# A hybrid decoder layer: another order of the seven products of a gate/up quad, and of the loads and sums where w_down begins

## The diff under test

It reorders the first three products of a quad: piece 0 now takes `raw[:, 0]`, piece 1 the sum `raw_e`, piece 2 `raw[:, 1]` (before: `raw[:, 1]`, `raw[:, 0]`, `raw_e`), with the operands and banks to match, `sum1` ahead of the gate convolution, and `sum2` behind piece 1. Where w_down begins, the form slots and the order of the form loads differ, the loads no longer wait for the first weights, the first weight load waits for one more piece, its sums 1 and 3 go from VectorE to GpSimd, and `down_lo(3)` stands behind the gate multiplications. The new convolution states are transposed, staged and stored in visits 0 and 1 (before: 2 to 4), forms 9 to 11 are loaded in visit 2 (before: 3 to 5), and rounds 1 to 3 of the last pair's activations are made and stored in visits 2, 4 and 6 (before: 25, 27 and 29).

```diff
@@ -53,7 +53,6 @@
     CHUNKS = ((0, 3), (3, 3), (6, 4), (10, 4), (14, 4), (18, 4))
     X2_CHUNK = 2
-    LATE_ROUNDS = {25: 1, 27: 2, 29: 3}
     JM = 4
@@ -173,7 +172,7 @@
         stage_b = sb("stage_b", [P, 2, 2, HALF], F32R, at=h_at + 2 * FORM + 12288)
         SLOT = JM * 2 * HALF * 4
-        slots = [sb(f"form{n}", [P, JM, 2, HALF], F32R, at=h_at + n * SLOT) for n in (2, 3, 0, 1, 9, 10, 8, 7, 6, 4, 5, 11)]
+        slots = [sb(f"form{n}", [P, JM, 2, HALF], F32R, at=h_at + n * SLOT) for n in (0, 1, 2, 3, 9, 10, 8, 7, 6, 4, 5, 11)]
         down0 = sb("down0", [P, JM, 2, 2, P], at=raw_at)
@@ -366,7 +365,7 @@
 
 
-            return (raw[:, 1], raw[:, 0], raw_e[:, :, :], raw_e[:, :, :], raw[:, 1], raw_d[:, :, :], raw[:, 0])[t]
+            return (raw[:, 0], raw_e[:, :, :], raw[:, 1], raw_e[:, :, :], raw[:, 1], raw_d[:, :, :], raw[:, 0])[t]
 
@@ -477,10 +476,9 @@
                 f0, n, g = visit(v)
                     sp.wait_ge(stage_b_out, 16 * (PAIRS - 2))
-                    sp.wait_ge(sum_done, 4 * (FT - STD) - 1)
-                elif v == 1:
-                    sp.wait_ge(form_landed[1], 16)
-                sp.wait_ge(lo_ready, N_LAST + 4 if v == 0 else D0 if v == 1 else D0 + NQ * (v - 1))
+                    sp.wait_ge(lo_ready, N_LAST + 5)
+                else:
+                    sp.wait_ge(lo_ready, D0 + NQ * (v - 1))
                 sp.dma_start(down_buf(v)[:, 0:n].rearrange("p j e n c -> p (j e) (n c)"),
@@ -694,7 +692,6 @@
                 pool.wait_ge(down_landed[v % 2], 16 * (v // 2 + 1))
                     pool.wait_ge(piece_done, D0)
-                    pool.wait_ge(s13_ready, 2)
                 g.tensor_tensor(down_sum(v), down_form(v, 6), down_form(v, 5), ALU.add).then_inc(s13_ready, 1)
@@ -712,14 +709,24 @@
 
             pool.wait_ge(stage_b_out, 16 * 2)
-            for k, n in ((0, 1), (1, 1), (2, 2), (3, 2), (4, 3), (5, 4), (6, 3)):
-                if k == 4:
-                    pool.wait_ge(down_landed[0], 16)
+            for k, n in ((0, 1), (1, 1), (4, 2), (6, 2), (2, 3), (3, 3), (5, 4)):
                 load_form(k, piece_done, N_LAST + n)
             store_act(PAIRS - 1, 0)
+            sums13(0)
             rows_ffn(FT - 1)
                 ch, gv = v // VISITS, v % VISITS
+                if v == 1:
+                    pool.wait_ge(rows_staged, 1)
+                    g.dma_start(new_ffn_prompt[0, 0].rearrange("r (t c) -> (r t) c", c=P), ffn_stage[0:2 * FT, 0, :]).then_inc(rows_out, 16)
...
+                if v == 2:
+                    pool.wait_ge(rows_out, 5 * 16)
+                    g.memset(facc[:, :], 0.0).then_inc(facc_done, 1)
                 if ch == X2_CHUNK + 1:
@@ -731,17 +738,6 @@
                     snap_add(v, 1, p5_snap, 2 * gv + 1, 1)
                     sums13(v + 1)
-                if v == 4:
-                    pool.wait_ge(rows_staged, 1)
...
-                if v == 5:
-                    pool.wait_ge(rows_out, 5 * 16)
-                    g.memset(facc[:, :], 0.0).then_inc(facc_done, 1)
                 if v >= VISITS:
@@ -751,10 +747,12 @@
                 if v == 1:
                         load_form(k, piece_done, N_LAST + 5)
-                elif 3 <= v <= 5:
-                    load_form(v + 6, lo_ready, D0 + 2 * NQ)
-                if v in LATE_ROUNDS:
-                    store_act(PAIRS - 1, LATE_ROUNDS[v])
+                if v == 2:
+                    for k in (9, 10):
+                        load_form(k, lo_ready, D0 + 2 * NQ)
+                    load_form(11, piece_done, N_LAST + 4)
+                if v in (2, 4, 6):
+                    store_act(PAIRS - 1, v // 2)
                 if 1 <= ch < len(CHUNKS) - 1 and gv < 5:
@@ -1034,12 +1032,14 @@
                 n = first_piece(i, u) + t
                 act.wait_ge(piece_done, n - 3)
-                if t < 2:
-                    act.wait_ge(raw_landed[1 - t], a_landed(i, u))
+                if t == 0:
+                    act.wait_ge(raw_landed[0], a_landed(i, u))
+                elif t == 2:
+                    act.wait_ge(raw_landed[1], a_landed(i, u))
                 elif t == 5:
                 else:
-                    act.wait_ge(sum_done, sums(i, u, {2: 1, 3: 2, 4: 3, 6: 4}[t]))
+                    act.wait_ge(sum_done, sums(i, u, {1: 1, 3: 2, 4: 3, 6: 4}[t]))
                 a.activation(w_hi[:, c], quad_form(t), ACT.Copy).then_inc(hi_ready, 1)
@@ -1102,13 +1102,13 @@
                 form_hi(i, u, 3)
                     silu(q - 1)
-                act.wait_ge(piece_done, n + 2)
+                act.wait_ge(piece_done, n + 1)
                 act.wait_ge(z_ready, q + HEADS)
                     act_hi(j, 1)
-                act.wait_ge(piece_done, n + 3)
+                act.wait_ge(piece_done, n + 2)
                 if u % 2 == 0:
@@ -1186,10 +1186,10 @@
                 down_hi(m + 5)
                 bank_snap(v, 2, 3, bank_a, u2_snap)
-                if v == 2:
+                if v == 0:
                     rows_stage()
-                if v in LATE_ROUNDS:
-                    act_hi(PAIRS - 1, LATE_ROUNDS[v])
+                elif v in (2, 4, 6):
+                    act_hi(PAIRS - 1, v // 2)
                 more = v + 1 < VISITS * len(CHUNKS)
@@ -1574,15 +1574,15 @@
 
 
+                dve.wait_ge(lo_ready, first_piece(i, u) + 2)
+                v.tensor_tensor(raw_e[:, :, :], raw_e[:, :, :], raw[:, 0], ALU.subtract).then_inc(sum_done, 1)
+
+            def sum3(i, u):
+                dve.wait_ge(sum_done, sums(i, u, 2))
+                v.tensor_tensor(raw[:, 0], raw[:, 0], raw_c[:, :, :], ALU.subtract).then_inc(sum_done, 1)
+
+            def sum4(i, u):
                 dve.wait_ge(lo_ready, first_piece(i, u) + 3)
-                v.tensor_tensor(raw_e[:, :, :], raw_e[:, :, :], raw[:, 0], ALU.subtract).then_inc(sum_done, 1)
-
-            def sum3(i, u):
-                dve.wait_ge(sum_done, sums(i, u, 3))
-                v.tensor_tensor(raw[:, 0], raw[:, 0], raw_c[:, :, :], ALU.subtract).then_inc(sum_done, 1)
-
-            def sum4(i, u):
-                dve.wait_ge(sum_done, sums(i, u, 2))
                 v.tensor_tensor(raw[:, 1], raw[:, 1], raw_e[:, :, :], ALU.subtract).then_inc(sum_done, 1)
@@ -1596,6 +1596,7 @@
                 gate_conv(q)
                     form_lo(1, 0, 1)
+                    sum2(1, 0)
                 if q == 1:
@@ -1618,7 +1619,6 @@
                     split2_lo(n + 6, 2)
                     form_lo(1, 0, 2)
-                    sum2(1, 0)
                 act_lo(q // 2, q % 2)
@@ -1679,7 +1679,7 @@
                     act_lo(j, 1)
                 form_lo(i, u, 5)
-                dve.wait_ge(piece_done, n + 2)
+                dve.wait_ge(piece_done, n + 3)
                 dve.wait_ge(s1_done, q - (STD - 1))
@@ -1691,10 +1691,8 @@
                 v.tensor_tensor(zpad[:, 2 + HALF:2 + SEQ], ps[:, b + 1, 0:m], snap[:, 0:m], ALU.add)
                                 ALU.add).then_inc(z_ready, 1)
-                if last:
-                    dve.wait_ge(down_landed[0], 16)
-                    v.tensor_tensor(down_sum(0), down_form(0, 6), down_form(0, 5), ALU.add).then_inc(s13_ready, 1)
-                    v.tensor_tensor(down_form(0, 6), down_form(0, 0), down_form(0, 6), ALU.subtract).then_inc(s13_ready, 1)
+                if not last:
+                    sum1(*nxt)
                 gate_conv(q)
@@ -1704,10 +1702,9 @@
                     down_s4(0)
                     form_lo(*nxt, 0)
-                    sum1(*nxt)
                     form_lo(*nxt, 1)
+                    sum2(*nxt)
                     form_lo(*nxt, 2)
-                    sum2(*nxt)
                     sum4(*nxt)
@@ -1737,9 +1734,9 @@
                 quad(FT // 4 - 1, u, last=u == 3)
             c21(FT - 1, 4)
-            down_lo(3)
             times_gate(FT - 1, PAIRS - 1, 1)
             act_t32(PAIRS - 1)
+            down_lo(3)
 
@@ -1803,9 +1800,9 @@
                 if vi + 1 < NV:
                     down_s4(vi + 1)
-                if vi in LATE_ROUNDS:
-                    act_lo(PAIRS - 1, LATE_ROUNDS[vi])
-                    if LATE_ROUNDS[vi] == 1:
+                if vi in (2, 4, 6):
+                    act_lo(PAIRS - 1, vi // 2)
+                    if vi == 2:
                         act_t4(PAIRS - 1)
@@ -2093,10 +2090,10 @@
 
 
-                if t in (0, 1, 4):
-                    return hq[:, {0: 1, 1: 0, 4: 3}[t], part, j, :]
-                if t in (2, 3):
-                    return tq[:, t - 2, part, j, :]
+                if t in (0, 2, 4):
+                    return hq[:, (0, 1, 3)[t // 2], part, j, :]
+                if t in (1, 3):
+                    return tq[:, t // 2, part, j, :]
                 if t == 6:
@@ -2121,11 +2118,11 @@
                     pe.wait_ge(act_prod, STD - 1 + u)
                     pe.wait_ge(quad_read, q - (STD + 1))
-                product(i, u, 0, b + 2, True, True)
-                product(i, u, 1, b, True, False)
```

(28 more changed lines are left out.)

## The program it belongs to

```python
def layer(x, mix_prev, ffn_prev, norm_mix_g, w_in, sgu_norm_g, w_s, b_s,
          conv_mix_w, conv_mix_b, out_norm_a_g, out_norm_b_g, w_out,
          norm_ffn_g, w_gate, w_up, conv_ffn_w, conv_ffn_b, w_down):
    h = rmsnorm(x, norm_mix_g)
    p = h @ w_in
    o1, o2, o3, o4 = A_WIDTH, 2 * A_WIDTH, 2 * A_WIDTH + B_WIDTH, 2 * A_WIDTH + 2 * B_WIDTH
    u = jax.nn.gelu(p[..., :o1])
    v = rmsnorm(jax.nn.gelu(p[..., o1:o2]), sgu_norm_g)
    bg, cg, xb = p[..., o2:o3], p[..., o3:o4], p[..., o4:]
    y_a = u * chunk_sgu(v, w_s, b_s)
    zc, new_mix = causal_dwconv(cg * xb, mix_prev, conv_mix_w, conv_mix_b)
    y_b = bg * zc
    y = jnp.concatenate([group_rmsnorm(y_a, out_norm_a_g, A_HEADS),
                         group_rmsnorm(y_b, out_norm_b_g, B_GROUPS)], axis=-1)
    x = x + y @ w_out
    h = rmsnorm(x, norm_ffn_g)
    gate, new_ffn = causal_dwconv(h @ w_gate, ffn_prev, conv_ffn_w, conv_ffn_b)
    x = x + (jax.nn.silu(gate) * (h @ w_up)) @ w_down
    return x, new_mix, new_ffn, v
```

## Where the time went without the edit

| | |
|---|---|
| median of 3 runs | 2329.38 us (2325.8 to 2331.65) |
| profiled execution | 2325.8 us, span 2324.1 us |
| mean granted TensorE clock | 0.992 |
| TensorE matmul busy (weight load) | 2269.7 us, 98% (2255.4 us, 97%) |
| VectorE busy | 1692.8 us, 73% |
| ScalarE busy | 973.3 us, 42% |
| GpSimd busy | 545.1 us, 23% |
| HBM read, written | 258.32 MB, 60.31 MB |

### One profiled run, no edit

One profiled execution on the slowest core, in us unless ns is written; L12 is line 12 of the kernel. 1 busy time (PEld: TensorE's weight loads), 2 busy tenths in 40 slices (PEclk: granted clock), 3 DMA queues, 4 the chain that ended last, 5 costly groups with the idle time before them and its releaser, 6 DMA issues. The chain is left out here.

```text
span 2324.1 us, 43971 instructions
## 1 busy us (share of the span) xinstructions
PE 2269.7 (98%) x16978; PEld 2255.4 (97%) x16978; DVE 1692.8 (73%) x2283; ACT 973.3 (42%) x1469; POOL 545.1 (23%) x639
## 2 busy tenths in 40 slices
PE   7999999999999899999999999999999999999995
PEld 7999999999999899999999999999999999999995
DVE  6347745455422676888888888888888899898896
ACT  6224322223111344445444544444544554444454
POOL 2310000000222101111111111111112366656685
PEclk9999999999999999999999999999999999999998
DMA  7322232323533244454443444435446657755522
GB/s 244 100 78 63 74 92 73 90 72 105 169 107 106 66 137 122 128 160 132 135 150 128 154 130 142 148 119 163 129 138 221 209 198 243 230 198 194 185 78 100
DMA packets 368937, 320.09 MB, mean 138 GB/s; under 512 B 8649, under 2 KB 348740, under 8 KB 363073
## 3 DMA queue, kind: packets, MB, share of 16 engines
q1 hardware_dynamic: 346320, 203.98, 29.9%
q0 software_dynamic: 22512, 114.69, 13.3%
HBM read 258.32 MB, written 60.31 MB: 137 GB/s over the span
## 5 line engine op out<-in xcount | busy, mean ns | idle before, releaser
L1830 PE MATMUL ps<-h_hi,w_hi 128*128 128x288 f32 x1792 | 531.8, 297 | 2.2 <-issue 2.0
L1832 PE MATMUL ps<-h_hi,w_lo 128*128 128x288 f32 x1792 | 528.1, 295 | 0.0
L1831 PE MATMUL ps<-h_lo,w_hi 128*128 128x288 f32 x1792 | 528.1, 295 | 0.0
L2170 PE MATMUL ps<-form,dw_hi 128*128 128x288 f32 x1232 | 367.5, 298 | 12.4 <-DVE dw_lo L1718 10.9
L2171 PE MATMUL ps<-form,dw_hi 128*128 128x288 f32 x1232 | 363.0, 295 | 0.0
L2172 PE MATMUL ps<-form,dw_lo 128*128 128x288 f32 x1232 | 362.3, 294 | 0.0
L1830 PEld LDWEIGHTS ps<-h_hi,w_hi 128*128 128x128 f32 x1792 | 336.6, 188 | 3.5 <-issue 2.7
L1831 PEld LDWEIGHTS ps<-h_lo,w_hi 128*128 128x128 f32 x1792 | 336.6, 188 | 0.0
L1832 PEld LDWEIGHTS ps<-h_hi,w_lo 128*128 128x128 f32 x1792 | 336.5, 188 | 0.0
L1223 DVE TENSOR_TENSOR w_lo<-raw,w_hi 128x1024 fp32r<-128x1024 f32 x128 | 162.8, 1301 | 205.8 <-ACT w_hi L787 205.7
L1718 DVE TENSOR_TENSOR dw_lo<-down,dw_hi 128x512 fp32r<-128x512 f32 (+1 forms) x282 | 264.1, 950 | 47.1 <-ACT dw_hi L801 44.6
(11 more groups left out here) (289 smaller groups left out, 5178.7 us busy)
## 6 DMA issues: line engine op xcount, KB each, us to landing
raw<-in_w_gate_dram SPq DMA_DIRECT2D x88, 512.0 KB, 4.6
raw<-in_w_in_dram SPq DMA_DIRECT2D x80, 512.0 KB, 4.5
down<-in_w_down_dram SPq DMA_DIRECT2D x32, 1024.0 KB, 5.6
form<-act_scratch POOLq DMA_DIRECT2D x28, 1152.0 KB, 8.0
act_scratch<-stage POOLq DMA_DIRECT2D x46, 576.0 KB, 4.5
raw_c<-in_w_up_dram SPq DMA_DIRECT2D x40, 512.0 KB, 3.8
raw_d<-in_w_up_dram SPq DMA_DIRECT2D x40, 512.0 KB, 5.0
raw<-in_w_out_dram SPq DMA_DIRECT2D x32, 512.0 KB, 4.0
```

Source lines behind the costliest of these rows:

```text
L1830: te.matmul(out, whi, xhi, start=start, stop=False)
L1831: te.matmul(out, whi, xlo, start=False, stop=False)
L1832: return te.matmul(out, wlo, xhi, start=False, stop=stop)
L2170: te.matmul(out, dw_hi[:, m % 4, j, :], act_f[:, j, 0, :], start=start and j == 0, stop=False, skip_group_check=True)
```

## On the chip

The kernel now needs 0.85% more time.

| | before | after |
|---|---|---|
| median of 4 runs | 2330.06 us (2325.8 to 2331.65) | 2348.53 us (2346.99 to 2352.07) |
| ratio | | 1.0085 (95%: 1.0066 to 1.0102) |
| profiled execution, span | 2325.8, 2324.1 us | 2352.12, 2350.4 us |
| first to last matmul of line 2111 (after: 2108), the quads, starts | 888.6 to 1782.9: 894.3 us | 888.9 to 1794.8: 905.9 us |
| from there to the last of line 2170 (after: 2167), w_down, starts | 1782.9 to 2299.0: 516.1 us | 1794.8 to 2325.3: 530.5 us |

The change made the kernel slower by 0.85%. The profiled execution of before is its fastest run, and that of after is slower than each of its four runs, so their difference of 26.3 us is larger than that of the medians (18.5 us); the stretches show where it lies: 11.6 us in the quads, 14.4 us from the end of the quads to the end of w_down, and nothing elsewhere (0.3 us).

A forecast was written before the change was run, and what follows sets the result against it. TensorE was taken to set the time, waiting only 10.9 us for VectorE's `dw_lo` over the second half. Quads +2, start of w_down +3, later waits -1 made +4 us on 2329.4, so 2333.5 us; range about 2322 to 2350 us.

The forecast's parts named there:

- That in an even quad piece 0 would be ready half a microsecond late: Even quads: w_gate's last-loaded half, issued at 1574.85, is split and its low part done near 1582.5; the next quad starts near 1582.
- 0 to 1 us in a minority of the quads, 2 us in all: Gate/up quads: new TensorE waits from the new product order, 0 to 1 us in some quads, 2 us in all.
- Moving `sum1` ahead of the convolution gives about a microsecond back: Quads: `sum1` in VectorE's 1.2 us wait for ScalarE, with the earlier bank read, gives about a microsecond back.
- 1 to 5 us of new waits where w_down begins: Start of w_down: later first load beside six or seven, sums on GpSimd, later fourth `dw_lo`; 1 to 5 us, 3 likely.
- The late rounds and the state rows move into visits with slack and cost nothing: w_down visits: the moved late rounds and state rows fall where there is slack, so they cost nothing.
- The gain forecast for the later waits: TensorE's later waits: perhaps 1 us of them goes.
- The worse case: Quads: strongest worse case, every even quad waiting over a microsecond, giving 2350 us.

## Looking back

### Why the prediction was wrong

The forecast was 2333.5 us, 4 us more than before (2 us in the quads, 3 us where w_down begins, 1 us off the later waits; these terms on 2329.4 give 2333.4); measured were 2348.53 us, 18.5 us more (ratio 1.0085, 1.0066 to 1.0102). The places of the loss were named, and their sizes were wrong: 2 us for the quads, which cost 8.2 us, 3 us for the start of w_down, where a first wait alone took 8.0 us, and nothing for three form loads in one visit, which made a second stall.

The main cause of the outcome is twofold, and in both halves it is mostly loads that land too late. A little under half is the quads' order: piece 0 takes the half of w_gate that is loaded last. With that order alone the kernel took 2339.15 us against 2330.93, and when that one load was cut to half its bytes TensorE's waits in the quads went from 6.7 us to none, the quads from 904.7 us to the 894.3 of before, and the time to 2327.67 us. The rest is where w_down begins: seven form loads and the first weights, and later three form loads at once and the weights of the next visit, share the 16 DMA engines. With the last three of the seven held until the weights have landed and the other three spread over three visits, the kernel took 2340.47 us, and the stretch from the quads to the end of w_down shrank from 530.5 to 518.6 us, where the order of the quads alone has 518.2. (The profiled execution of the changed kernel is slower than its median, the other faster; by the medians the two repairs give 8.1 us.)

**That in an even quad piece 0 would be ready half a microsecond late: right.** Ahead of the even quad that starts at 1591.6 us TensorE stood 0.6 us, and the load came last: ScalarE waited 2.79 us for it and VectorE 0.37 us for ScalarE.

**"0 to 1 us in a minority of the quads, 2 us in all": the count was right, the sum too small by a factor of four or more.** Ahead of 13 of the 40 quads TensorE stood 0.3 to 2.1 us, 10.2 us in all by the matmul starts; 12 of these are in the list of waits, with 7.8 us, mostly because the first 0.16 us of each stall is covered by the record of the matmul before it. All but one of the 13 come two quads (some 45 us) or a multiple of that apart. Ahead of the other 8 even quads the same chain was in time, in 6 of them by less than 0.4 us, and with the order of the quads alone partly other quads were late. So half a microsecond in one quad was a fair size for one, and the sum failed: some thirteen times 0.8 us make ten, not two.

**"Moving `sum1` ahead of the convolution gives about a microsecond back": this step failed; nothing came back.** The sum was to fill a wait of VectorE, but there it meets a load itself, that of the second half of w_up (1.64 us idle in that quad, up to 3.48 us in others). Where the load of piece 0 came last, an earlier VectorE could not help; in 5 of the 13 late quads VectorE itself came last, an estimated 1.6 us of the 10.2. Yet the early place is necessary: with `sum1` behind piece 0's low part the order of the quads alone took 2429.23 us.

**"1 to 5 us of new waits where w_down begins": right in kind, too small.** The first weights took 18.7 us to land instead of 13.0, and TensorE stood 8.0 us. With four form loads ahead of them and three held back they landed in 9.7 us and the first product didn't wait. The prediction had seen the added loads, the move of the sums to GpSimd and the later low part of the fourth product; all three cost. The sums queued behind three issues and a store when the later loads were held, and the second product waited 3.92 us; the fourth product waited 2.3 us in the changed kernel, its low part standing behind the gate multiplications. Two things were not priced or too low. One is the clock: in the 10 us that hold the end of the 8.0 us stall the granted clock was 0.67, and for 3 us matmuls started 0.24 us apart instead of 0.13, the lower of the two levels (1.2 instead of 2.4 GHz). Behind the two stalls 29 matmuls started at that distance, which cost an estimated 3 us. The Trainium skill, "TensorE: Matmul & The Clock Gate", section "What's actually happening", says that a gate lets through half of the clock's pulses or all of them by how busy the array has lately been; the spacing agrees with it. The other is the sharing: the prediction counted six or seven form loads beside the weights, but not the 5.7 us by which they would land later. The Trainium skill, "DMA: Bandwidth & Descriptors", section "Queues, rings and completion order", says that each DMA engine takes turns between the queues that have work, a packet at a time; the trace agrees in that a load in another queue than the form loads was held up with them.

**"The late rounds and the state rows move into visits with slack and cost nothing": not tested by itself, and the trace speaks against it.** In the visits behind them the fourth product waited 1.34, 1.74 and 1.04 us, which it didn't before; in the first of these VectorE's sum took 2.81 us beside GpSimd's sums, which had stood behind the stores of the states. Forms 9 to 11, which the change moves into one visit, weren't priced at all, and they made the second stall (2.98 and 1.47 us): with them loaded one a visit the changed kernel took 2343.13 us, 5.4 us less, those two waits were gone, and the clock stayed at 1.00 there. The gain forecast for the later waits, 1 us, was too small: TensorE's listed waits between 1930 and 2190 us fell from 5.1 us to 0.3 us.

**The worse case, "every even quad waiting over a microsecond, 2350 us": near the measured time by luck.** Twelve even quads waited, most of them under a microsecond, and w_down brought the rest.

### What to carry to other kernels

Where an engine is fed by a chain that repeats (release of a buffer, load, split, low part), compare the chain's length with the time that the products behind it cover in each kind of iteration. If it is too long by half a microsecond in one iteration, multiply by the number of iterations of that kind before calling the term small: here 12 of the 20 even quads were late, by some 0.8 us each. Don't give the operand that lands last to the first product. Ahead of a change of phase count the bytes in flight beside the load that the new phase begins with. Holding the others back can take its wait away, but look at what queues behind the held issues on the same engine: here the sums on GpSimd did, and the second product waited for them.

### What the runs showed of the hardware

The first weights of w_down, 768 KB, landed 18.7 us after their issue with seven form loads of 864 KB about them, 13.0 us in the kernel before, where four were issued with them, and 9.7 us where four were issued up to 3.7 us ahead of them and three held back. A stall of 8.0 us cost more than itself: TensorE went on at half the pace for the next 3 us, 11 distances of 0.24 us instead of 0.13, an estimated 1.2 us. VectorE's sum over 128x384, 0.55 us elsewhere, took 2.57 us in the kernel before, 2.54 us with the loads held and 2.81 us in the changed kernel, each time beside GpSimd's sums; other overlaps with them cost less (1.35 and 1.36 us).
